# A two-layer chunk-causal encoder step on eight cores: tokens split before their norm is known, the bias table expanded in pieces, norms summed by parts

## The chip, the cores and the metric

The kernel runs on the 8 cores of one Trainium2 chip: cores 0 to 3 are one die, cores 4 to 7 the other. Cores 0 to 6 run the body that the program calls "prompt", each for its own chunk of 64 tokens of the prompt; core 7 runs the body "sample". The metric is device time in microseconds (us) of the slowest core, the median of the runs shown.

## The reference

Two layers. Each normalises its tokens, projects them once into mixer q, k, v, a memory query and a gate z, attends (stick-breaking attention in layer 0, sliding-window attention with a relative-position bias in layer 1, and in both a cross attention into 256 memory tokens), gates with silu(z), projects back, and adds the normalised result to the residual.

```python
def rmsnorm(x, g):
    xf = x.astype(jnp.float32)
    y = xf * lax.rsqrt(jnp.mean(xf * xf, axis=-1, keepdims=True) + EPS)
    return (y * g.astype(jnp.float32)).astype(x.dtype)

# layer: x <- x + RMSNorm_post(W_out @ (concat(mixer_out, mem_out) * silu(z)))
def band_bias(rel_bias, n_q, n_k):
    rel = jnp.arange(n_k)[None, :] - WINDOW - jnp.arange(n_q)[:, None]
    b = jnp.take(rel_bias, t5_bucket(rel), axis=0)
    b = jnp.transpose(b, (2, 0, 1)).reshape(SWA_KV_HEADS, SWA_GROUP, n_q, n_k)
    return b.astype(jnp.float32)
```

A token's norm is one number per token, and the gain g one number per feature. So W @ (g * x * r), with r the token's root, is (W @ (g * x)) * r: the root can be applied before the projection or behind it.

## The kernel before

**Weights.** They are stored as tiles of 128x1024 (512 KB), and a prompt core walks through 88 of them in one order: memory keys and values of layer 0 (tiles 0 to 7), values v of the first 8 heads (8 to 15), memory gate and memory query (16 to 23), key 24, the heads from tile 28 on (three tiles a head: key, query, gate), the output projection (64 to 79), memory tiles of layer 1 (80 to 87). They pass through a ring of six slots in SBUF. SyncE loads them (load_tile, L522), each as soon as TensorE has used the tile six before it; ScalarE rounds each one to fp32r (split_hi, L1136, prompt_w_hi); GpSimd (L673) or VectorE (L1404, for the tiles in the list vector_lo) forms the rest w - w_hi (prompt_w_lo). A product in layer 0 is then w_hi*h_hi + w_lo*h_hi + w_hi*h_lo, three TensorE passes (L692). Layer 1 uses plain fp32 matmuls on pairs of tiles of 1 MB, called raw here (load_raw, L573). Seven raw pairs (early_raw) are loaded among the ring tiles, the others behind the last ring tile.

**Order.** Every engine works strictly in the order of its program, and SyncE issues its DMAs in program order too: a load whose slot isn't free holds all behind it. VectorE's helper chain makes an instruction wait for the one before it.

**Opening.** The memory tokens are rounded on ScalarE (L1154) and their rests formed on VectorE (L1365). The 512 prompt tokens are normalised first: ScalarE squares them, VectorE adds the eight feature slices (sum_x, L1374 to L1377), one TensorE product with ones sums over partitions (norm_sum), ScalarE takes the root, and VectorE scales the tokens in four blocks of 128 tokens (scale_block, L1388), with a rounding on ScalarE and a rest on VectorE (rest_block, L1396) for each. Then the value products v(0, t), t = 0 to 3, can start, block by block.

**Bias.** VectorE writes 24x255 values (bias_rows), SyncE stores them to DRAM, and later one DMA from DRAM to DRAM (L607) expands them to bias_full: 24x64 rows of 768 bytes, 1152 KB. Layer 1 loads bias_full to SBUF (L640) in two DMAs.

**Heads.** For each of the 12 heads TensorE does scores, the next head's keys and queries, suffixes (they wait for sp_lo and carry_lo from VectorE), the gate z, and outputs. VectorE evacuates with add_halves (two operations), builds silu (L1505 to L1507), and the split sums up to prompt_carry_lo (L1584); GpSimd's rests of the next three tiles wait for carry_lo.

**Norms.** The output of layer 0 (8 products) is squared on ScalarE, and one TENSOR_REDUCE (sum_squares, L1348) adds the slices when the last has come; the same again for the new tokens. In layer 1 the last output product is transposed in two halves (y1t), copied, squared, reduced (L1779), summed by TensorE, and add_residual (L1352, L1632) applies gain and root in 8 operations and adds the residual in 2.

## Time and profile before

| what | us |
|---|---|
| time, median of 3 runs (494.58 to 496.34) | 495.48 |
| the profiled execution's own time | 496.29 |
| its span, core 3 (the slowest) | 494.8 |
| spans of cores 0, 1, 2 | 481.5, 488.6, 489.0 |
| spans of cores 4, 5, 6 | 491.9, 482.0, 485.9 |
| span of core 7 (sample) | 474.3 |
| TensorE busy, core 3 | 439.5 (89%) |
| VectorE busy | 281.8 (57%) |
| ScalarE busy | 183.2 (37%) |
| GpSimd busy | 154.6 (31%) |

TensorE is busy for 89% of the span, and 76% of the chain that ended last is its work; DMA has 9% of that chain and VectorE 7%. What a change is worth is therefore read at the places where TensorE stands still, and from who it waits for there.

### The profile page before, as it was taken

The page shows a single profiled execution, that of the slowest core. Times are in us where ns is not written, and L with a number is a line of the kernel's source. Part 1 is how long each engine was busy: PE and PEld are TensorE (multiplying, and loading weights), DVE is VectorE, ACT ScalarE, POOL GpSimd, SP SyncE. Part 2 cuts the span into 40 slices and gives each one's busy share as a digit, 9 for nine tenths or more (in the row PEclk, how much of TensorE's full clock was granted, in tenths as well). Part 3 has the DMA queues.
Part 4 walks back from the last instruction along what each step waited for, and adds up shares of the span by engine and source line. Part 5 has one row for each costly group of instructions (what it writes and reads, how often), then busy time and mean ns, then how long its engine had stood idle before and what let it go on. Part 6 is the DMA issues. An engine that isn't in the chain of part 4 may idle for free.

```text
span 494.8 us, 8546 instructions; the slowest of 8 cores (474.3 to 494.8 us)
## 1 busy us (share of the span) xinstructions
PE 439.5 (89%) x3054; PEld 397.8 (80%) x3054; DVE 281.8 (57%) x507; ACT 183.2 (37%) x290; POOL 154.6 (31%) x68
## 2 busy tenths in 40 slices
PE   0898899999999937999999999999876999999970
PEld 0887899998999827999999999999876998666650
DVE  1979621133885336677776677786469933364412
ACT  4763311153343142545455444552536200133300
POOL 0463743388241515444455554440000000000000
PEclk9999999999999976999999999999989999999985
DMA  6967132297023961345423433347997999999001
GB/s 182 308 220 223 56 95 112 112 274 223 7 81 123 148 202 44 145 150 198 153 93 130 131 132 127 95 166 251 321 345 237 343 311 247 301 333 325 4 0 28
DMA packets 29968, 86.27 MB, mean 174 GB/s; under 512 B 5352, under 2 KB 10016, under 8 KB 29920
## 3 DMA queue, kind: packets, MB, share of 16 engines
q1 hardware_dynamic: 28192, 85.26, 53.7%
q8 instruction: 27, 0.44, 0.4%
q10 hardware_dynamic: 1728, 0.39, 0.4%
q14 instruction: 21, 0.17, 0.1%
HBM read 82.18 MB, written 4.64 MB: 175 GB/s over the span
## 4 chain that ended last, share of the span: by engine, by line
PE 76%; DMA 9%; DVE 7%; ACT 3%; issue 2%; SPq 0%; DVEq 0%; ACTq 0%
PE ps L692 74%; DMA prompt_w_in<-weights 8%; PE ps L695 2%; DVE prompt_x_tok L1388 2%; DMA prompt_mem_tok<-mem 1%; DVE prompt_mh_lo L1365 1%; ACT prompt_mh_hi L1154 1%; ACT prompt_w_hi L1136 1%; DVE prompt_rstd L1348 1%; DVE prompt_w_lo L1404 1%; DVE prompt_h L1396 0%; DVE prompt_sig L1505 0%; ACT prompt_prob L1205 0%; DVE prompt_y L1352 0%; DVE prompt_sig L1506 0%
## 5 line engine op out<-in xcount | busy, mean ns | idle before, releaser
L673 POOL TENSOR_TENSOR prompt_w_lo<-prompt_w_in,prompt_w_hi 128x1024 fp32r<-128x1024 f32 x64 | 154.4, 2435 | 177.3 <-ACT prompt_w_hi L1136 99.6
L692 PE MATMUL ps<-prompt_h,prompt_w_hi 128*128 128x384 f32 (+1 forms) x448 | 135.9, 376 | 0.0
L1136 ACT ACTIVATE prompt_w_hi<-prompt_w_in 128x1024 fp32r<-128x1024 f32 x88 | 91.2, 1053 | 89.2 <-DMA prompt_w_in<-weights 89.2
L692 PE MATMUL ps<-prompt_h,prompt_w_lo 128*128 128x192 f32 (+1 forms) x352 | 102.1, 290 | 0.0
L692 PEld LDWEIGHTS ps<-prompt_h,prompt_w_hi 128*128 128x128 f32 x448 | 84.1, 190 | 7.3
L692 PE MATMUL ps<-prompt_w_hi,prompt_h 128*128 128x256 f32 x384 | 70.3, 284 | 2.3 <-DVE prompt_mem_v L1433 1.7
L692 PEld LDWEIGHTS ps<-prompt_h,prompt_w_lo 128*128 128x128 f32 x352 | 67.7, 192 | 4.3
L692 PEld LDWEIGHTS ps<-prompt_w_hi,prompt_h 128*128 128x128 f32 x384 | 60.2, 192 | 3.2 <-issue 3.2
L692 PE MATMUL ps<-prompt_w_lo,prompt_h 128*128 128x256 f32 x192 | 54.3, 283 | 0.0
L692 PE MATMUL ps<-prompt_u,prompt_w_hi 128*128 128x384 f32 x128 | 38.7, 371 | 5.2 <-DVE prompt_w_lo L1404 5.2
L1404 DVE TENSOR_TENSOR prompt_w_lo<-prompt_w_in,prompt_w_hi 128x1024 fp32r<-128x1024 f32 x24 | 32.5, 1367 | 13.7 <-ACT prompt_w_hi L1136 13.1
L692 PEld LDWEIGHTS ps<-prompt_w_lo,prompt_h 128*128 128x128 f32 x192 | 36.8, 192 | 0.0
L692 PE MATMUL ps<-prompt_w,prompt_h 128*64 128x256 f32 (+4 forms) x320 | 35.7, 358 | 0.0
L692 PE MATMUL ps<-prompt_u,prompt_w_lo 128*128 128x192 f32 x128 | 32.8, 256 | 0.0
L692 PEld LDWEIGHTS ps<-prompt_w,prompt_h 128*64 128x64 f32 (+1 forms) x320 | 24.2, 142 | 10.1 <-issue 1.8
L692 PE MATMUL ps<-prompt_mh_hi,prompt_w_hi 128*128 128x256 f32 x64 | 18.9, 324 | 14.2 <-ACT prompt_w_hi L1136 13.4
L692 PEld LDWEIGHTS ps<-prompt_u,prompt_w_hi 128*128 128x128 f32 x128 | 24.8, 194 | 6.0 <-issue 6.0
L1505 DVE TENSOR_SCALAR prompt_sig<-prompt_sig 128x192 f32<-128x192 f32 x12 | 18.5, 1538 | 18.9 <-ACT prompt_sig L1256 18.9
L1464 DVE COPY prompt_sb_v<-ps 128x256 f32<-128x256 f32 x24 | 9.8, 419 | 33.9 <-PE ps L692 33.3
L1253 ACT ACTIVATE prompt_sb_e<-ps 128x704 f32<-128x704 f32 x12 | 9.1, 761 | 47.9 <-PE ps L692 47.9
L692 PEld LDWEIGHTS ps<-prompt_mh_hi,prompt_w_hi 128*128 128x128 f32 x64 | 14.4, 225 | 14.4 <-issue 14.4
L692 PEld LDWEIGHTS ps<-prompt_u,prompt_w_lo 128*128 128x128 f32 x128 | 25.3, 198 | 0.0
(177 smaller groups left out, 692.2 us busy)
## 6 DMA issues: line engine op xcount, KB each, us to landing
prompt_w_in<-weights SPq DMA_DIRECT2D x88, 512.0 KB, 5.5
prompt_w<-weights SPq DMA_DIRECT2D x26, 1024.0 KB, 11.1
prompt_mem_tok<-mem SPq DMA_DIRECT2D x4, 512.0 KB, 6.3
prompt_x_tok<-x SPq DMA_DIRECT2D x4, 512.0 KB, 12.3
bias_full<-bias_rows SPq DMA_DIRECT2D x1, 1152.0 KB
prompt_bias<-bias_full SPq DMA_DIRECT2D x2, 576.0 KB, 12.9
out_mk<-prompt_mem_kT SPq DMA_DIRECT2D x2, 512.0 KB, 10.2
out_mv<-prompt_mem_v SPq DMA_DIRECT2D x2, 512.0 KB, 10.9
```

The source lines that it names most:

```text
L673: G.tensor_tensor(w_lo[:, s, :, :], w_in[:, s, :, :], w_hi[:, s, :, :].bitcast(F32), ALU.subtract).then_inc(S("w_lo_done"), 1)
L692: return nc.tensor.matmul(out, lhs, rhs, start=start, stop=True, skip_group_check=True)
L695: return nc.tensor.transpose(out, in_, ident[0:rows, 0:rows])
L1136: A(w_hi[:, w % RING, :, :], w_in[:, w % RING, :, :], ACT.Copy).then_inc(S("w_hi_done"), 1)
L1154: i = A(mh_hi[:, k, :], mt[:, k, :], ACT.Copy, scale=gains[:, 2, l, k:k + 1])
L1253: A(e[:, :], flat[:, 0:SB], ACT.Exp).then_inc(S("a_done"), 1)
L1348: V.tensor_reduce(rs[:, 0:cols], src[:, :, 0:cols].rearrange("p k n -> p n k"), AX.X, ALU.add).then_inc(S("sq_summed"), 1)
L1365: i = V.scalar_tensor_tensor(out=mh_lo[:, k, :], in0=mt[:, k, :], scalar=gains[:, 2, l, k:k + 1], in1=mh_hi[:, k, :].bitcast(F32), op0=ALU ...
L1388: i = V.scalar_tensor_tensor(out=dst[:, k, cols], in0=x_tok[:, k, cols], scalar=gains[:, 0, 0, k:k + 1], in1=ps[:, NORM_BANK, cols], op0=A ...
L1404: V.tensor_tensor(w_lo[:, s, :, :], w_in[:, s, :, :], w_hi[:, s, :, :].bitcast(F32), ALU.subtract).then_inc(S("w_lo_done_v"), 1)
L1464: done(V.tensor_copy(vtok[:, t, g * 2 * P:(g + 1) * 2 * P], ps[:, bank(name), 0:2 * P]), name)
L1505: chain(V.tensor_scalar(sigma, sigma, 1.0, None, ALU.add))
```

## The change

The diff has five parts.

1. Opening. The tokens aren't normalised ahead of the products. ScalarE rounds gain*x slice by slice (round_x), VectorE forms the rests slice by slice (rest_x, 8 operations of 128x512), and the root is multiplied in when a product is evacuated: values by a per-token scalar, keys, queries and gates by a row. add_halves has three operations for it in place of two. The sums of squares and the norm product come behind the first two value products (norm_tokens). SyncE loads tile 0 ahead of the memory tokens. VectorE forms the rests of tiles 1 to 9 (before: 1, 3, 5, 7), GpSimd that of tile 0 and all from 10 on that it had.
2. Bias. bias_full has another layout and is expanded by 12 DMAs of 96 KB (rows of 768 bytes as before), one behind every third tile from tile 20 to tile 53; the load to SBUF is one DMA of rows of 9216 bytes, ahead of raw 14 and no longer behind it, and the mask is added at its first use.
3. early_raw has 5 pairs: behind tiles 42, 46 and 50 as before, then behind 74 and 80, where before it was 74, 76, 78 and 80.
4. Norms of layer 0: the squares of output m are added when they come (sum_output), the squares of the new tokens by a tree of three additions (sum_tokens); ScalarE takes the root ahead of the rounding of tile 85.
5. Tail: the first half's transpose stands in the middle of the last product group, ScalarE squares straight from PSUM, TensorE sums the slices with products by ones, and the root is applied by two wide multiplications.

```diff
-            self.early_raw = [T_HEAD + 14, T_HEAD + 18, T_HEAD + 22] + [T_OUT0 + 2 * EARLY_OUT + 2 * i for i in range(1, 5)]
+            self.early_raw = [T_HEAD + 14, T_HEAD + 18, T_HEAD + 22] + [T_OUT0 + 2 * EARLY_OUT + 2, T_OUT0 + 2 * EARLY_OUT + 8]
...
-        self.vector_lo = [] if past else [1, 3, 5, 7] + list(range(T_OUT0 + EARLY_OUT, RING_TILES))
+        self.vector_lo = [] if past else list(range(1, T_V + 2)) + list(range(T_OUT0 + EARLY_OUT, RING_TILES))
...
+        load_tile(0)
         load_mem_half(0)
         load_mem_half(1)
-        load_tile(0)
         load_tile(1)
-        load_x(0)
         load_tile(2)
-        load_x(1)
+        load_tile(3)
         for dst, src in ((consts[:, :], a["consts"]), (sink[:, :], a["sink"]), (bt[0:NBUCKET, :], a["buckets"]), (rb[0:NBUCKET, :], a["rel_bias"])):
             sp.dma_start(dst, src).then_inc(S("consts_in"), 16)
-        load_tile(3)
         load_tile(4)
         load_tile(5)
-        load_x(2)
+        load_x(0)
         if sh.past:
-            load_x(3)
...
             if w == RING and not sh.past:
+                load_x(1)
+            if w == RING + 1 and not sh.past:
+                load_x(2)
                 load_x(3)
             if w == T_V + sh.ring + 1:
                 sp.wait_ge(S("bias_sb"), 1)
                 sp.dma_start(a["bias_rows"], bias_rows[0:SWH, :]).then_inc(S("bias_out"), 16)
-            if w == T_HEAD + sh.ring + 1:
+            t, rest = divmod(w - (T_V + sh.ring + 6), 3)
+            if rest == 0 and 0 <= t < SWT:
                 sp.wait_ge(S("bias_out"), 16)
-                sp.dma_start(a["bias_full"], bass.AP(a["bias_rows"].tensor, CHUNK - 1,
-                                                     [[REL, SWH], [-1, CHUNK], [1, KEYS]])).then_inc(S("bias_full"), 16)
+                src = bass.AP(a["bias_rows"].tensor, 2 * t * REL + CHUNK - 1, [[REL, 2], [-1, CHUNK], [1, KEYS]])
+                sp.dma_start(a["bias_full"][:, t, :].rearrange("(h q) k -> h q k", h=2), src).then_inc(S("bias_full"), 16)
...
+            if n == sh.raw_order.index(sh.bias_at):
+                sp.wait_ge(S("bias_full"), 16 * SWT)
+                sp.dma_start(bias[:, 0, :, :], a["bias_full"]).then_inc(S("bias_in"), 16)
             load_raw(n)
-            if n == sh.raw_order.index(sh.bias_at):
-
-                sp.wait_ge(S("bias_full"), 16)
-                for half in range(2):
-                    src = a["bias_full"].rearrange("(t two) q k -> two q t k", two=2)[half]
-                    sp.dma_start(bias[half * CHUNK:(half + 1) * CHUNK, 0, :, :], src).then_inc(S("bias_in"), 16)
...
+        def norm_tokens():
+            pe.wait_ge(S("ln_done"), 1)
+            pe.wait_ge(S("bias_sb"), 1)
+            pe.wait_ge(S("sq_summed"), 2)
+            mm(ps[:, NORM_BANK, 0:NK], ones, rs[:, 0:NK], True)
+            for t in range(sh.vblocks):
+                i = mm(ps[:, O_BANK, 2 * P + t:2 * P + t + 1], rs[:, t * P:(t + 1) * P], ones[:, 0:1], t == 0)
+            i.then_inc(S("sum_done"), 1)
         def head_values(g):
             s = weight_pair(t_value(g))
             for t in range(sh.vblocks):
-                if g == 0:
-
-                    pe.wait_ge(S("tok_lo"), 2 + t + 1)
                 values(("v", g, t), (h,) if sh.past else (h[:, :, 0, :], h[:, :, 1, :]), slice(t * P, (t + 1) * P), P, s)
+                if g == 0 and t == min(1, sh.vblocks - 1):
+                    norm_tokens()
...
+            if (half, c) == (1, 1):
+                multiply_group(out, p, gated, KT, False, range(0, KT // 2))
+                moved(pe, ("out1", 0))
+                turn_tiles(("y1t", 0), y_tok[:, 0, :])
+                i = multiply_group(out, p, gated, KT, False, range(KT // 2, KT))
+            else:
+                i = multiply_group(out, p, gated, c * KT, not c)
...
+        def sum_outputs(half):
+            pe.wait_ge(S("sq_done"), 6 + KT + 2 + half + 1)
+            for k in range(half * KT // 2, (half + 1) * KT // 2):
+                i = mm(ps[:, NORM_BANK, 0:NO], ones, y1_sq[:, k, :], k == 0)
+            return i
+        sum_outputs(0)
         moved(pe, ("out1", 1))
         turn_tiles(("y1t", 1), y_tok[:, 1, :])
-        for half in range(2):
-
-            pe.wait_ge(S("sq_summed"), 4 + half + 1)
-            i = mm(ps[:, NORM_BANK, 0:NO], ones, rs[:, half * NO:(half + 1) * NO], half == 0)
-        i.then_inc(S("sum_done"), 1)
+        sum_outputs(1).then_inc(S("sum_done"), 1)
...
+        def sum_output(m):
+            dve.wait_ge(S("sq_done"), 6 + m + 1)
+            i = V.tensor_tensor(rs[:, 0:NQ], y_sq[:, 0, :] if m == 1 else rs[:, 0:NQ], y_sq[:, m, :], ALU.add)
+            if m < KT - 1:
+                chain(i)
+            else:
+                i.then_inc(S("sq_summed"), 1)
+        def sum_tokens():
+            dve.wait_ge(S("sq_done"), 6 + KT + 2)
+            chain(V.tensor_tensor(y_sq[:, 0:4, :], y_sq[:, 0:4, :], y_sq[:, 4:8, :], ALU.add))
+            chain(V.tensor_tensor(y_sq[:, 0:2, :], y_sq[:, 0:2, :], y_sq[:, 2:4, :], ALU.add))
+            V.tensor_tensor(rs[:, 0:NQ], y_sq[:, 0, :], y_sq[:, 1, :], ALU.add).then_inc(S("sq_summed"), 1)
...
+        for m in range(MH):
+            mem_keys_evac(0, m)
+        dve.wait_ge(S("bias_ready"), 1)
+        V.tensor_copy(bias_rows[0:SWH, :], ps[0:SWH, O_BANK, 0:REL]).then_inc(S("bias_sb"), 1)
+        rest_x(0)
+        split_lo(6)
+        rest_x(1)
+        mem_values_evac(0, 0, 0)
+        rest_x(2)
+        mem_values_evac(0, 1, 0)
+        rest_x(3)
+        split_lo(8)
+        split_lo(9)
+        for q in range(4):
+            sum_x(q)
+        dve.wait_ge(S("rstd_done"), 2)
...
-            if sh.past:
-                done(V.tensor_scalar(dst, ps[:, b, 0:NQ], scale, None, ALU.mult), name)
-                return
-            chain(V.tensor_scalar(dst, ps[:, b, 0:NQ], scale, None, ALU.mult))
-            done(V.scalar_tensor_tensor(out=dst, in0=ps[:, b, NQ:2 * NQ], scalar=scale, in1=dst, op0=ALU.mult, op1=ALU.add), name)
+            if not sh.past:
+                chain(V.tensor_copy(dst, ps[:, b, NQ:2 * NQ]))
+                chain(V.tensor_tensor(ps[:, b, 0:NQ], ps[:, b, 0:NQ], dst, ALU.add))
+            done(V.scalar_tensor_tensor(out=dst, in0=ps[:, b, 0:NQ], scalar=scale, in1=rq, op0=ALU.mult, op1=ALU.mult), name)
...
+        dve.wait_ge(S("rstd_done"), 5)
+        for half, ks in enumerate(halves):
+            dve.wait_ge(S("y_gained"), half + 1)
+            V.tensor_tensor(y1[:, ks, :], y1[:, ks, :], rs[:, 0:NO].unsqueeze(1).broadcast_to([P, KT // 2, NO]), ALU.mult).then_inc(
+                S("norm_used"), 1)
+        for half, ks in enumerate(halves):
+            dve.wait_ge(S("norm_used"), 2 + half + 1)
+            res = x_res[:, ks, NQ - NO:NQ]
+            V.tensor_tensor(res, res, y1[:, ks, :], ALU.add).then_inc(S("x_new"), 1)
...
+        def round_x(q):
+            if sh.past:
+                return
+            act.wait_ge(S(f"x_in{q}"), 16)
+            for k in range(q * KT // 4, (q + 1) * KT // 4):
+                A(h[:, k, 0, :], x_tok[:, k, :], ACT.Copy, scale=gains[:, 0, 0, k:k + 1]).then_inc(S("tok_hi"), 1)
...
+        rstd(2, NQ)
         split_hi(RING_TILES - 3)
-        rstd(2, NQ)
         split_hi(RING_TILES - 2)
+        for half in range(2):
+            ks = slice(half * KT // 2, (half + 1) * KT // 2)
+            act.wait_ge(S("x_new"), half + 1)
+            squares(y_sq[:, ks, :], x_res[:, ks, :])
         split_hi(RING_TILES - 1)
-        act.wait_ge(S("x_new"), 2)
-        squares(y_sq[:, :, :], x_res[:, :, :])
...
+            else:
+                for k in quarter:
+                    dve.wait_ge(S("tok_hi"), KT + k + 1)
+                    V.scalar_tensor_tensor(out=h[:, k, 1, :], in0=x_tok[:, k, :], scalar=gains[:, 0, 0, k:k + 1],
+                                           in1=h[:, k, 0, :].bitcast(F32), op0=ALU.mult, op1=ALU.subtract).then_inc(S("tok_lo"), 1)
```

VectorE in the opening (prompt body), behind the sums of squares of before. x_tok are the prompt's tokens, x_sq their squares, w_lo the rests of weight tiles, h the split tokens. Before:

```order
L1404 TENSOR_TENSOR prompt_w_lo<-prompt_w_in,prompt_w_hi 128x1024
L1388 SCALAR_TENSOR_TENSOR prompt_x_tok<-prompt_x_tok,prompt_gains,ps 128x128 x16
L1396 TENSOR_TENSOR prompt_h<-prompt_x_tok,prompt_h 128x8x128
L1433 TENSOR_SCALAR prompt_mem_v<-ps,prompt_mem_rstd 128x256 x2
L1388 SCALAR_TENSOR_TENSOR prompt_x_tok<-prompt_x_tok,prompt_gains,ps 128x128 x8
L1396 TENSOR_TENSOR prompt_h<-prompt_x_tok,prompt_h 128x8x128
L1388 SCALAR_TENSOR_TENSOR prompt_x_tok<-prompt_x_tok,prompt_gains,ps 128x128 x8
L1396 TENSOR_TENSOR prompt_h<-prompt_x_tok,prompt_h 128x8x128 x2
```

And now:

```order
L1504 COPY prompt_bias_rows<-ps 24x255
L1461 SCALAR_TENSOR_TENSOR prompt_h<-prompt_x_tok,prompt_gains,prompt_h 128x512 x2
L1469 TENSOR_TENSOR prompt_w_lo<-prompt_w_in,prompt_w_hi 128x1024
L1461 SCALAR_TENSOR_TENSOR prompt_h<-prompt_x_tok,prompt_gains,prompt_h 128x512 x2
L1469 TENSOR_TENSOR prompt_w_lo<-prompt_w_in,prompt_w_hi 128x1024
L1497 TENSOR_SCALAR prompt_mem_v<-ps,prompt_mem_rstd 128x256
L1461 SCALAR_TENSOR_TENSOR prompt_h<-prompt_x_tok,prompt_gains,prompt_h 128x512 x2
L1497 TENSOR_SCALAR prompt_mem_v<-ps,prompt_mem_rstd 128x256
L1461 SCALAR_TENSOR_TENSOR prompt_h<-prompt_x_tok,prompt_gains,prompt_h 128x512 x2
L1469 TENSOR_TENSOR prompt_w_lo<-prompt_w_in,prompt_w_hi 128x1024 x2
L1497 TENSOR_SCALAR prompt_mem_v<-ps,prompt_mem_rstd 128x256 x2
L1442 TENSOR_TENSOR prompt_rstd<-prompt_x_sq 128x512
```

The sums of squares, of which the first is the last row here, stood ahead of the scaling; now seven of them stand behind all rests and behind the rests of tiles 6 to 9.

SyncE around the expansion of the bias table. w_in are ring tiles, out_v is an output of the kernel. Before:

```order
L522 DMA prompt_w_in<-weights 128x1024 x9
L607 DMA bias_full<-bias_rows 1536x1x192
L522 DMA prompt_w_in<-weights 128x1024
L614 DMA out_v<-prompt_sb_v 64x1536
L522 DMA prompt_w_in<-weights 128x1024 x6
```

And now, at the same tiles:

```order
L536 DMA prompt_w_in<-weights 128x1024 x3
L625 DMA bias_full<-bias_rows 128x1x192
L536 DMA prompt_w_in<-weights 128x1024
L631 DMA out_v<-prompt_sb_v 64x1536
L536 DMA prompt_w_in<-weights 128x1024 x2
L625 DMA bias_full<-bias_rows 128x1x192
L536 DMA prompt_w_in<-weights 128x1024 x3
```

One DMA of 1152 KB ahead of tile 36 has become twelve of 96 KB, with three tiles between one and the next.

SyncE at the end of the ring (tiles 72 to 87), with raw pairs w1_3 and on. Before:

```order
L522 DMA prompt_w_in_59<-weights 128x1024 x3
L573 DMA prompt_w1_3_99<-weights 128x2x1024
L522 DMA prompt_w_in_59<-weights 128x1024 x2
L573 DMA prompt_w1_4_100<-weights 128x2x1024
L522 DMA prompt_w_in_59<-weights 128x1024 x2
L573 DMA prompt_w1_5_101<-weights 128x2x1024
L522 DMA prompt_w_in_59<-weights 128x1024 x2
L573 DMA prompt_w1_6_102<-weights 128x2x1024
L522 DMA prompt_w_in_59<-weights 128x1024 x7
L573 DMA prompt_w1_7_103<-weights 128x2x1024
```

And now:

```order
L536 DMA prompt_w_in_60<-weights 128x1024 x3
L586 DMA prompt_w1_3_100<-weights 128x2x1024
L536 DMA prompt_w_in_60<-weights 128x1024 x6
L586 DMA prompt_w1_4_101<-weights 128x2x1024
L536 DMA prompt_w_in_60<-weights 128x1024 x7
L586 DMA prompt_w1_5_102<-weights 128x2x1024
```

The pairs w1_5 and w1_6 have moved behind the last ring tile, and w1_4 four tiles down.

## Rows read from the trace of the kernel before

**Rows 1.** The page: 40 slices of 12.4 us, TensorE's busy tenths and GB/s moved

```profile
PE   0898899999999937999999999999876999999970
GB/s 182 308 220 223 56 95 112 112 274 223 7 81 123 148 202 44 145 150 198 153 93 130 131 132 127 95 166 251 321 345 237 343 311 247 301 333 325 4 0 28
```

**Rows 2.** TensorE's waits: for whom, us in total, times, longest

```profile
PE ps L692 <- ACT prompt_w_hi L1136: 13.4, 1, 13.4
PE ps L692 <- DVE prompt_sp_lo L1578: 11.5, 1, 11.5
PE ps L692 <- DVE prompt_w_lo L1404: 7.4, 6, 2.1
PE ps L692 <- DVE prompt_rstd L1348: 3.7, 1, 3.7
```

**Rows 3.** Timeline of VectorE in the opening: start, us, instruction

```profile
19.24 2.59 DVE L1418 TENSOR_TENSOR prompt_mem_rstd<-prompt_mem_sq 128x256 f32<-128x256 f32 x1
...
29.40 1.23 DVE L1404 TENSOR_TENSOR prompt_w_lo<-prompt_w_in,prompt_w_hi 128x1024 fp32r<-128x1024 f32 x1
...
34.97 0.69 DVE L1377 TENSOR_TENSOR prompt_rstd<-prompt_rstd,prompt_x_sq 128x512 f32<-128x512 f32 x1
35.58 3.41 DVE L1404 TENSOR_TENSOR prompt_w_lo<-prompt_w_in,prompt_w_hi 128x1024 fp32r<-128x1024 f32 x1
39.31 4.22 DVE L1388 SCALAR_TENSOR_TENSOR prompt_x_tok<-prompt_x_tok,prompt_gains,ps 128x128 f32<-128x128 f32 x16 [0.33 <-ACT ps L1146]
```

**Rows 4.** Timeline of GpSimd in the opening

```profile
19.15 2.39 POOL L673 TENSOR_TENSOR prompt_w_lo<-prompt_w_in,prompt_w_hi 128x1024 fp32r<-128x1024 f32 x1 [3.36 <-ACT prompt_w_hi L1136]
...
35.36 5.88 POOL L673 TENSOR_TENSOR prompt_w_lo<-prompt_w_in,prompt_w_hi 128x1024 fp32r<-128x1024 f32 x2 [1.06 <-ACT prompt_w_hi L1136]
```

**Rows 5.** Timeline of TensorE in the opening

```profile
29.12 1.12 PE L692 MATMUL ps<-prompt_mh_hi,prompt_w_lo 128*128 128x256 f32 x8
...
53.76 0.35 PE L692 MATMUL ps<-prompt_w_hi,prompt_h 128*128 128x256 f32 x1 [1.74 <-DVE prompt_mem_v L1433]
```

**Rows 6.** Timeline of SyncE at the bias table

```profile
154.72 1.66 SPq L607 DMA_DIRECT2D bias_full<-bias_rows  x1
```

**Rows 7.** Chain that ended last, 150 to 190 us: start, us, what

```profile
160.25 19.29 DMA prompt_w_in<-weights
```

**Rows 8.** Stretches of 2 us: busy time and instructions of each engine, PEclk, DMA share

```profile
192.00:194.00 2.00, 2.00 (x9) 2.00 (x9) 0.00 (x0) 1.17 (x2) 2.00 (x2) 0.50 0.00 0
194.00:196.00 2.00, 2.00 (x15) 2.00 (x15) 0.72 (x2) 0.06 (x1) 2.00 (x2) 1.00 0.07 16
```

**Rows 9.** Timelines of GpSimd and VectorE in a head

```profile
232.91 7.05 POOL L673 TENSOR_TENSOR prompt_w_lo<-prompt_w_in,prompt_w_hi 128x1024 fp32r<-128x1024 f32 x3 [6.96 <-DVE prompt_carry_lo L1584]
...
237.23 0.36 DVE L1487 SCALAR_TENSOR_TENSOR prompt_z<-ps,prompt_z 128x192 f32<-128x192 f32 x1
238.15 1.94 DVE L1505 TENSOR_SCALAR prompt_sig<-prompt_sig 128x192 f32<-128x192 f32 x1 [0.56 <-ACT prompt_sig L1256]
```

**Rows 10.** Timelines of ScalarE and VectorE in layer 0's output stage

```profile
352.57 1.06 ACT L1136 ACTIVATE prompt_w_hi<-prompt_w_in 128x1024 fp32r<-128x1024 f32 x1 [4.84 <-DMA prompt_w_in<-weights]
...
365.00 1.06 ACT L1136 ACTIVATE prompt_w_hi<-prompt_w_in 128x1024 fp32r<-128x1024 f32 x1 [3.43 <-DMA prompt_w_in<-weights]
...
378.24 2.75 DVE L1348 TENSOR_REDUCE prompt_rstd<-prompt_y_sq 128x192 f32<-128x1536 f32 x1 [0.56 <-ACT prompt_y_sq L1263]
```

**Rows 11.** Chain that ended last, 465 to 495 us

```profile
479.27 0.38 PE ps L695 x2
...
481.29 0.42 DVE prompt_y_tok L1773
...
483.79 0.59 DVE prompt_rstd L1779
...
486.05 0.93 DVE prompt_y L1352 x5
...
487.96 0.42 DVE prompt_x_res L1632
```

260 lines of the change are left out of this document (125 added, 135 removed).

## Prediction

> **What bounds the kernel now.** I read the page's slices first [rows 1]: TensorE stands at 8 or 9 tenths in most of them, and lower in the first slice, in the fifteenth (a 3, at 173 to 186 us), around the thirtieth and in the last three. So the engine that bounds is TensorE, and the change can only win where it stands still. The list of its waits says for whom [rows 2]: 13.4 us once for the first rounded tile (the start), 11.5 us once for sp_lo (the fifteenth slice), 7.4 us in six pieces for w_lo, 3.7 us for the sum of squares of layer 0's output. Rows 3 to 5 show the opening, rows 6 to 8 the long stall, rows 9 a head, rows 10 the end of layer 0, rows 11 the tail. I go through them in this order, for core 3, the slowest, whose span is 494.8 us.
>
> **Opening.** Before, the value products of the last token block start at 53.76 [rows 5]; 24 matmuls of 0.12 us take 2.9 us, but the three blocks before it set their pace by VectorE, and the block ends near 59.5 with what stands between. I follow VectorE in the new order. The memory key products end at 29.12 + 1.12 = 30.2 [rows 5]; tile 0 now comes ahead of the memory tokens, and with it the first matmul some 2.7 us earlier (the first wait of 13.4 becomes about 10.6: two transfers of 512 KB at 345 GB/s, the best slice [rows 1], are 3.0 us), so they end near 27.7. Then VectorE does a copy (0.4), eight rests of 128x512 (0.69 each like the addition at 34.97 [rows 3], 5.5), four weight rests at 1.23 [rows 3] (4.9) and evacuations (0.9): 11.7 us. The first value product therefore has all its slices near 39.5, and two of them end near 45.3. Behind them TensorE waits for the sums of squares: seven additions of 128x512 that now stand behind all the rests. They start near 40.3, when VectorE is done. At 0.8 us each with the gap behind each (0.69 plus the chained wait) they end at 45.9, TensorE doesn't wait, and with the norm products (1.6) and two blocks (5.8) the last one ends at 53.3: 6.2 us won.
>
> That needs VectorE undisturbed, and the trace speaks against it. At 19.24 VectorE's addition of 128x256, of 0.4 us by its size, took 2.59, while GpSimd's rest ran from 19.15 for 2.39 [rows 3, 4]; at 35.58 a weight rest took 3.41 instead of 1.23 beside GpSimd's two from 35.36 for 5.88 [rows 3, 4]. Sixteen scalings with one operand in PSUM, from 39.31, went at 0.26 each while GpSimd was still at work until 41.24. The changed order has additions with both operands in SBUF just where GpSimd gets tiles 10 and 11 (the first two tiles that are its own again; their rounding is ready near 40.3). Each of its rests holds VectorE for 2.4 us: 4.8 us, the sums end at 50.7 and the last block at 58.1. TensorE then stands still for 5.4 us; after a stall of this kind the granted clock was 0.50 for a while [rows 8], so I add 0.7 and have 58.8, a gain of **0.7 us**. Bounds: 6.2 won, and 2 lost (if the clock stays low over both blocks). I take the disturbed value since rows 3 and 4 show the pair overlapping each time that both have such work.
>
> The Trainium skill, "SBUF — State Buffer", section "Who interferes with whom", says that a VectorE instruction with two SBUF inputs and a GpSimd instruction that reads SBUF share a port pair which the first one holds, and that with at most one SBUF input there is no such contention; by that rule the 2.59 against 0.4 and the undisturbed scalings are what is to be expected, and the trace agrees.
>
> **Bias table.** One DMA of 1152 KB is issued at 154.72 [rows 6], ahead of tile 36, and tile 36, issued at 160.25, lands 19.29 us later [rows 7], where the page's median for a tile is 5.5. ScalarE stands behind that tile, its sigma stands behind ScalarE, and TensorE waits 11.5 us for sp_lo [rows 2]. The stall also costs clock: in 192 to 194 us TensorE is granted 0.50 and gets 9 matmuls done, in the next two microseconds 15 at 1.00 [rows 8]; it works at half the clock from 188.68 to 194.05, which is worth about 2.2 us more (5.4 us at 9 against 15, some 40%). The twelve pieces carry 96 KB each. 19.29 - 5.5 = 13.8 us for 1152 KB is 1.15 us for each, and a head needs 13.9 us for three tiles that are 1.5 us each on the wire (512 KB at 345 GB/s): 9.3 us of slack, so one piece between three tiles is covered. In the stage of tiles 20 to 27 the ring has less slack but the page's slices there move 56 to 112 GB/s only [rows 1]. The whole **13.65 us** (11.47 in the chain and 2.2) go, on core 3. On the other cores this gap is shorter (8.5 on core 4, at most 9.6 on the rest), so core 4, with 491.9, falls less: it becomes the rival for the slowest, see below.
>
> **Heads.** add_halves takes three operations of 0.36 with gaps in place of two [rows 9], 0.46 us more before z is there. In a head VectorE's chain from the gate to carry_lo starts GpSimd's three rests (7.05 us from 232.91), and these hold VectorE's sigma (1.94 where 0.25 is its size [rows 9]) until GpSimd is done; the loop over both engines takes 14.4 us when it is held so, TensorE's head 13.9, and the loop falls back in step when it slips out. carry_lo is in time by 0.5 us. Adding 0.46 eats this: TensorE waits a little in some heads, and I take **0.6 us lost**. Bounds: nothing, and 12 heads x 0.46 = 5.5. GpSimd's 5 rests fewer don't matter here.
>
> **Output stage of layer 0.** Tiles are late: ScalarE waits 4.84 and 3.43 us for them [rows 10] and TensorE has gaps of 2.1, 0.9 and 2.0 us. Two raw pairs, 1 MB each, at 345 GB/s 3.0 us each [rows 1], go from ahead of tile 83 to behind the ring: up to 6.1 us less on the wire. Of it I take what the gaps hold, 3.9, since the ring frees a slot only with TensorE. The reduction of 2.75 us [rows 10] becomes an addition of about 0.4 (2.4 less), but VectorE has six more additions and TensorE's earlier end meets tiles 81 to 87, whose rests it does in the same queue; from there the norm product comes at about 376.9 where it was at 381.1. **4.3 us won**, bounds 2 (only the reduction) and 8 (both in full). The raw pairs that now land later have cover: layer 1 is TensorE-bound from 400 to 479, and the last pair lands about 16 us before its use.
>
> **Tail.** Now: last product group ends at 479.27, transpose 0.38, copy, square, reduction, only then y_tok at 481.29, transpose, copy, square, reduction 0.59 at 483.79, product, root at 485.3 to 486, eight scalings from 486.05, last addition at 487.96 for 0.42 [rows 11]. New: the first transpose is inside the group, so y_tok is at 479.6, transpose to 480.7, square from PSUM to 481.2, four products with ones to 481.9, root to 482.5, two wide multiplications (0.42 each with gaps) and two additions: the last ends at about 484.1 instead of 488.38. **4.2 us won**, bounds 3 and 5.
>
> **Sum.** -0.7 - 13.65 + 0.6 - 4.3 - 4.2 = -22.2, span 472.6. The profiled execution took 496.29 with this span, 1.5 us more, and was 0.8 above the median: 472.6 + 1.5 - 0.8 = 473.3. Core 4 by the same terms, with 8.5 + 2 for the bias gap: 491.9 - 0.7 - 10.5 + 0.6 - 4.3 - 4.2 = 472.8. Two cores of the same length leave the slowest a little above either: **473.5 us**.
>
> **The rivals.**
> A. Forecast, 473.5. Chance 0.50.
> B. The sums of squares escape GpSimd (its tile 10 is late or its order is another), 5.5 us more won: 468. For it: the overlap hangs on one microsecond in the opening, and cores differ. Chance 0.22.
> C. The heads become bound by the loop of VectorE and GpSimd: 0.46 us in each of 12 heads, 5.5 in all instead of 0.6: 478.4, in the range 476 to 482 with a smaller gain at the output stage. For it: 0.46 against the slack of 0.5. Against: sigma gives back time when it escapes [rows 9]. Chance 0.20.
> D. The change doesn't do what it says: tile 36's stall was ScalarE's or the ring's and not the big DMA's; then 13.65 stay and the time is 487. Against: the landing of that tile [rows 7]. Chance 0.04.
> E. Slower than before: a DMA from DRAM to DRAM costs a fixed time on the queue whatever its size. Each of the 12 pieces then holds the tiles behind it for p us. Up to 9.3 us a head covers it; beyond, TensorE waits 12 times (p - 9.3). The gains of 22 are eaten from p = 11.1; at p = 13.8, what the big one cost, it is 473.5 + 12 x 4.5 = 527. Against it: pieces of 768-byte rows in proportion are 1.15 us. Chance 0.04.
>
> **How the numbers follow.** About 0.3% (1.5 us) is what a measurement of this kernel tells from no change. Faster by more than that: A, B, C and D, 0.95 with a little off for terms that fail together; within it 0.01; slower 0.04, E. The range reaches from B, with its own spread of 3, to C: 465 to 480.5.
>
> **What would show each step.** Opening: in the changed profile, TensorE waits for sq_summed (the norm product of 512 columns behind the second value block) for about 5 us, and some of VectorE's seven additions take 2.4 us or more while GpSimd works; B shows them all at 0.7 and no wait. Bias: no tile lands over 8 us after its issue between 100 and 230 us, no wait over 3 us for sp_lo, and PEclk stays at 9 in those slices; D shows the old stall. Heads: TensorE's waits for carry_lo or sp_lo come to under 1 us in sum; C shows ten or more of them. Output stage: the norm product of layer 0 near 377 less the 14 won before it. Tail: 4.8 us from the last product of out1 to the last addition, where it was 9.1. The prediction is wrong if a resource that I haven't seen under load takes over: the slowest core changes from 3 to another whose gap was small, or the twelve pieces delay tiles.

## The result, and the profile after

The changed kernel took 491.39 us (median of four timings) against 495.65 before. Two of the four, 533.96 and 493.43, fell in a slower state of the chip, with a lower granted clock on some cores, and the ratio of 0.9874 (95% interval 0.9839 to 0.9909) leaves them out. The forecast was 473.5 us with a range of 465 to 480.5. The direction was right and the size was wrong: 1.3% in place of 4.5%, and the time lies outside the range.

The runs below were timed on several chips, each beside the kernel before, whose median there was 495.18 to 499.18 us. Runs of different chips are therefore compared by their ratio to it, and their microseconds only roughly.

The spans of the cores say at once where to look. Core 3, on which the whole sum was made, fell from 494.8 to 473.4, by 21.4 us where 22.2 were forecast. But the slowest core is now core 5, which had 482.0 in the profile before and has 486.6. So the list of spans is the first view of the kernel after:

```profile
core 1: 486.3 us, clock 0.975
core 2: 485.6 us, clock 0.976
core 3: 473.4 us, clock 0.982
core 4: 476.2 us, clock 0.984
core 5: 486.6 us, clock 0.975
```

A profile is one execution. In the executions of the kernel before that are on record each of cores 0 to 5 has spans from about 477 to over 495 us, and each of them is the slowest in some; core 3 of the changed kernel has 473.4 here, and 482.8 and 487.1 in two others. What follows compares one profile with one profile, and the causes are taken from the runs.

TensorE's waits on core 5 after (for whom, us in total, times, longest), to be read beside [rows 2]:

```profile
PE ps L707 <- ACT prompt_mh_hi L1204: 11.3, 1, 11.3
PE ps L707 <- DVE prompt_w_lo L1469: 6.3, 6, 1.5
PE ps L707 <- POOL prompt_w_lo L688: 6.1, 1, 6.1
PE ps L707 <- DVE prompt_rstd L1445: 4.1, 1, 4.1
PE ps L710 <- DVE prompt_z_tok L1765: 1.6, 1, 1.6
PE ps L707 <- DVE prompt_rstd L1407: 1.3, 1, 1.3
```

The long waits for sp_lo (11.5 us on core 3) are gone on every core; 0.3 to 0.4 us are left. Three waits stand out beside the list of before: 6.1 us for a rest of GpSimd, 4.1 for the sums of the token squares (L1445), and 1.6 for z_tok in layer 1. The first is on cores 0, 1, 2, 5 and 6 (2.5, 5.4, 5.6, 6.1 and 4.0 us), with 0.6 on core 4 and nothing on core 3; the other two are on all of them. The chain that ended last on core 5 shows what the first is made of (start, us, what):

```profile
96.83 0.33 SPq L536
...
97.25 0.71 SPq L625
...
98.06 12.40 DMA prompt_w_in<-weights
...
110.54 1.06 ACT prompt_w_hi L1179
...
111.74 2.36 POOL prompt_w_lo L688
...
114.23 10.83 PE ps L707 x58
```

SyncE issues tile 20 (L536), then the first of the twelve pieces of the bias table (L625), then tile 21, and this tile lands 12.40 us later. The tiles behind it land late too; the medians from issue to landing of the tiles issued between 94 and 118 us, on core 5 and then on core 3, are

```profile
prompt_w_in<-weights SPq DMA_DIRECT2D x7, 512.0 KB, 12.0
prompt_w_in<-weights SPq DMA_DIRECT2D x10, 512.0 KB, 6.0
```

It is the picture of [rows 6] and [rows 7], 60 us earlier in the program and on a DMA of 96 KB in place of 1152. The stall takes clock with it, in stretches of 2 us of core 5 (busy time and instructions of TensorE, its weight loads, VectorE, ScalarE, GpSimd; then PEclk, DMA share, GB/s):

```profile
108.00:110.00 2.00, 0.12 (x2) 0.00 (x0) 1.08 (x3) 0.00 (x0) 0.00 (x0) 1.00 0.33 76
...
112.00:114.00 2.00, 0.00 (x0) 0.00 (x0) 0.00 (x0) 1.65 (x3) 2.00 (x1) 0.50 1.03 387
114.00:116.00 2.00, 1.77 (x7) 1.80 (x8) 0.00 (x0) 0.78 (x2) 2.00 (x2) 0.50 0.44 164
```

To see the terms apart I cut the span of two cores at the same instructions of TensorE in both traces (us; the last column runs to VectorE's last addition):

| stretch | core 3 before | core 3 after | core 5 before | core 5 after |
|---|---|---|---|---|
| start to the first gate product behind the values | 94.14 | 95.14 | 92.96 | 96.59 |
| to the first head's carry_lo product (tiles 20 to 28) | 70.12 | 69.82 | 70.05 | 77.81 |
| eleven heads on | 166.28 | 155.10 | 157.34 | 155.11 |
| to the last output product | 41.05 | 33.84 | 37.85 | 37.83 |
| to the norm product | 9.55 | 8.77 | 10.34 | 8.77 |
| to the start of layer 1 | 19.49 | 19.41 | 20.73 | 19.41 |
| to the last addition | 87.75 | 84.24 | 86.06 | 84.30 |
| sum | 488.38 | 466.32 | 475.33 | 479.82 |

In these two profiles core 5 had little of the old bias stall to lose (2.9 us of idle time for sp_lo), and it pays 3.6 us in the opening and 7.8 us at tiles 20 to 28.

### The profile page after: what moved, and what is told of

Same layout as the page of the kernel before. It is cut to its first block, busy times and chain, and to the rows that moved or that the text cites. A ratio compares the mean times of both kernels' runs of the same rounds, so it can differ in the third digit from the quotient of the medians.

```text
span 486.6 us, 8724 instructions; the slowest of 8 cores (465.3 to 486.6 us)
## 1 busy us (share of the span) xinstructions
PE 443.0 (91%) x3074; PEld 400.0 (82%) x3074; DVE 287.9 (59%) x522; ACT 183.3 (38%) x298; POOL 140.8 (29%) x63
## 4 chain that ended last, share of the span: by engine, by line
PE 67%; DVE 16%; DMA 6%; issue 5%; ACT 3%; SPq 1%; DVEq 1%; POOL 0%; ACTq 0%; POOLq 0%
PE ps L707 65%; DMA prompt_w_in<-weights 5%; DVE prompt_w_lo L1469 2%; DVE prompt_sig L1565 1%; PE ps L710 1%; DMA prompt_mem_tok<-mem 1%; DVE prompt_sig L1566 1%; DVE prompt_x_sq L1444 1%; DVE prompt_sb_e L1625 1%; DVE prompt_sp_lo L1638 1%; DVE prompt_carry L1642 1%; DVE prompt_mh_lo L1434 1%; ACT prompt_prob L1382 1%; ACT prompt_mh_hi L1204 1%; DVE prompt_bias L1745 1%
## 5 line engine op out<-in xcount | busy, mean ns | idle before, releaser
L688 POOL TENSOR_TENSOR prompt_w_lo<-prompt_w_in,prompt_w_hi 128x1024 fp32r<-128x1024 f32 x59 | 140.6, 2411 | 190.4 <-ACT prompt_w_hi L1179 111.5
L707 PE MATMUL ps<-prompt_w_hi,prompt_h 128*128 128x256 f32 x384 | 72.4, 290 | 0.0
L707 PEld LDWEIGHTS ps<-prompt_w_hi,prompt_h 128*128 128x128 f32 x384 | 62.1, 198 | 0.4 <-issue 0.4
L1469 DVE TENSOR_TENSOR prompt_w_lo<-prompt_w_in,prompt_w_hi 128x1024 fp32r<-128x1024 f32 x29 | 35.4, 1246 | 9.9 <-ACT prompt_w_hi L1179 9.7
L707 PE MATMUL ps<-prompt_u,prompt_w_hi 128*128 128x384 f32 x128 | 37.5, 363 | 3.3 <-DVE prompt_w_lo L1469 3.3
L707 PEld LDWEIGHTS ps<-prompt_w_lo,prompt_h 128*128 128x128 f32 x192 | 38.1, 198 | 0.0
L1524 DVE TENSOR_SCALAR prompt_sb_v<-ps,prompt_token_rstd 128x256 f32<-128x256 f32 x24 | 11.4, 482 | 44.0 <-PE ps L707 37.9
L1565 DVE TENSOR_SCALAR prompt_sig<-prompt_sig 128x192 f32<-128x192 f32 x12 | 26.9, 2242 | 6.5 <-ACT prompt_sig L1316 6.5
L707 PE MATMUL ps<-prompt_mh_hi,prompt_w_hi 128*128 128x256 f32 x64 | 16.9, 322 | 11.3 <-ACT prompt_mh_hi L1204 11.3
L707 PEld LDWEIGHTS ps<-prompt_mh_hi,prompt_w_hi 128*128 128x128 f32 x64 | 12.8, 207 | 12.1 <-issue 11.4
```

Source lines behind the costliest of these rows:

```text
L688: G.tensor_tensor(w_lo[:, s, :, :], w_in[:, s, :, :], w_hi[:, s, :, :].bitcast(F32), ALU.subtract).then_inc(S("w_lo_done"), 1)
L707: return nc.tensor.matmul(out, lhs, rhs, start=start, stop=True, skip_group_check=True)
L1469: V.tensor_tensor(w_lo[:, s, :, :], w_in[:, s, :, :], w_hi[:, s, :, :].bitcast(F32), ALU.subtract).then_inc(S("w_lo_done_v"), 1)
L1524: done(V.tensor_scalar(vtok[:, t, g * 2 * P:(g + 1) * 2 * P], ps[:, bank(name), 0:2 * P], rs_tok[:, t:t + 1], None, ALU.mult), name)
L1565: chain(V.tensor_scalar(sigma, sigma, 1.0, None, ALU.add))
```

## The experiments

The theory: the first piece of the bias table delays the tiles behind it (theory P). The rivals: the loads of all cores come together because the opening has changed (Q), or a piece costs a stall wherever it stands (R).

**1. All pieces later.** Behind tiles 32 to 65.

```diff
-            t, rest = divmod(w - (T_V + sh.ring + 6), 3)
+            t, rest = divmod(w - (T_V + sh.ring + 18), 3)
```

> The changed kernel with all twelve pieces of the bias table twelve ring tiles later (behind tiles 32 to 65, before 20 to 53), nothing else. Theory P: the first pieces, in the dense stage of tiles 20 to 26, hold the tiles behind them on cores 0, 1, 2, 5 and 6; then here TensorE's wait for a rest of GpSimd (2.5 to 6.1 us in the changed kernel) is gone on every core, tiles 21 to 24 land within 6.5 us of their issue (12 us on core 5 now), and the time is 479 to 482. Rival Q: the tiles land late there because the changed opening brings the loads of all cores together, whatever the pieces do; then the wait stays and the time is 488 to 491. Rival R: the pieces cost a stall wherever they stand; then it moves into the heads and the time is 485 or more.

Measured: 481.55 us, ratio to the kernel before 0.9696 (0.9664 to 0.9727). The wait for GpSimd's rest is gone on every core, tile 21 lands within 5.6 us of its issue on each, and in the critical chain of core 5 the stretch is one piece of TensorE's work:

```profile
84.88 40.15 PE ps L707 x274
```

P holds, Q and R fall: twelve pieces in the heads cost no wait that the list shows. There they aren't slow either: the tile behind a piece lands 3.0 to 6.7 us after its issue, on all prompt cores. So it isn't the slack of the heads that hides a slow piece; the same piece is slow at one place and quick at the other.

**2. Only the first piece away.** Behind tile 56; the second and third stay behind tiles 23 and 26.

```diff
+            if w == T_V + sh.ring + 42:
+                t, rest = 0, 0
+            elif t == 0:
+                rest = 1
```

> The changed kernel with only the first of the twelve pieces moved, from behind tile 20 to behind tile 56; the second stays behind tile 23, the third behind tile 26. Theory P as a matter of place: the second and third piece still stand in the dense stage, so a part of the stall is left, 483 to 487. Theory P as a matter of the first piece alone (its first use of that path is slow): the stall is gone, 479 to 482. Rival Q: 488 to 491.

Measured: 482.27 us, ratio 0.9715 (0.9683 to 0.9747), the same as run 1 within the intervals. Nothing is left of the stall: no core waits for a rest of GpSimd. One piece of twelve, 96 KB, was the whole of it.

**3. Only the first piece early.** It stays behind tile 20, the other eleven stand behind tiles 35 to 65.

```diff
-            t, rest = divmod(w - (T_V + sh.ring + 6), 3)
+            t, rest = divmod(w - (T_V + sh.ring + 18), 3)
+            if w == T_V + sh.ring + 6:
+                t, rest = 0, 0
+            elif t == 0:
+                rest = 1
```

> The changed kernel with the first piece of the bias table left behind tile 20 and the other eleven twelve tiles later, on all cores. If a single piece at that place makes the stall, tiles 21 to 24 land 9 to 12 us after their issue on most cores, TensorE waits 3 to 6 us for GpSimd's rest and the time is 487 to 491. If it takes the pieces behind 23 and 26 as well (three in the dense stage), it is 480 to 483.

Measured: 494.54 us, ratio 0.9899 (0.9812 to 0.9986): over the expected 487 to 491, on a chip where the kernel before took 499.18, and by the ratio the same as the changed kernel. The stall is back with a single piece: TensorE waits 7.3, 8.8, 6.9 and 5.0 us on cores 0, 1, 2 and 5. Chain of core 0:

```profile
97.54 0.71 SPq L629
...
98.36 13.59 DMA prompt_w_in<-weights
```

**4 and 5. Whose piece.** The late places on core 7 alone, then on cores 0 to 6 alone.

```diff
-            t, rest = divmod(w - (T_V + sh.ring + 6), 3)
+            t, rest = divmod(w - (T_V + sh.ring + (18 if sh.past else 6)), 3)
```

> The changed kernel with the pieces late on core 7 alone (the sample body); cores 0 to 6 have theirs behind tiles 20 to 53 as in the change. If the stall comes from each core's own first piece, it stays: 487 to 491. If it comes from core 7's pieces, which run from 65 us on and last up to 15 us each, it is gone: 480 to 483.

> The converse: pieces late on cores 0 to 6, and on core 7 as in the change. If the stall comes from each core's own first piece, it is gone: 480 to 483. If it comes from core 7's pieces, it stays: 487 to 491.

Measured: 491.74 us, ratio 0.9818 (0.973 to 0.9907), with the early pieces on the prompt cores (here core 3 has the stall too, 5.9 us, and a span of 490.5); 483.4, ratio 0.9688 (0.9619 to 0.9756), with them on core 7 only. Both are 0.4 to 0.7 us above what was expected, on the same chip as run 3. It is the pieces of the prompt cores and not those of core 7. Which prompt core is hit differs from profile to profile: that core 3 escaped in the profile of the changed kernel is luck. Whether a core is hit by its own piece or by another prompt core's isn't separated, since all seven have theirs at the same tile.

**6. One tile later.** The single early piece behind tile 21.

```diff
-            if w == T_V + sh.ring + 6:
+            if w == T_V + sh.ring + 7:
```

> As the kernel with the single early piece, but with that piece one tile later, behind tile 21 (the others behind tiles 35 to 65). If any piece in the stage of tiles 20 to 26 ahead of the first burst makes the stall, 487 or more again. If only the place between tiles 20 and 21 does it (the two that follow a pause of the queue), it is 480 to 484, as with the first piece behind tile 23.

Measured: 491.55 us, ratio 0.9895 (0.9862 to 0.9929). The same stall, now on tile 22 (it lands 10.2 to 15.2 us after its issue on cores 0 to 5, tile 21 at most 6.3).

**7, 8 and 9. What in the piece.** All pieces late, and behind tile 20 an extra DMA of 96 KB from DRAM to DRAM that nothing needs: 24 rows of 4096 bytes; 128 rows of 768 bytes read one behind the other; and the same 128 rows, but each beginning 4 bytes before the last, as in a piece, read from the weights.

```diff
+            if w == T_V + sh.ring + 6:
+                sp.wait_ge(S("bias_out"), 16)
+                sp.dma_start(dst, src).then_inc(S("bias_full"), 16)
...
+ 7: src = bass.AP(a["weights"].tensor, 0, [[KT * P, 24], [1, KT * P]])
+ 8: src = bass.AP(a["weights"].tensor, 0, [[KEYS, P], [1, KEYS]])
+ 9: src = bass.AP(a["weights"].tensor, CHUNK - 1, [[REL, 2], [-1, CHUNK], [1, KEYS]])
```

> All twelve pieces twelve tiles later, and behind tile 20 a DMA of the same 96 KB from DRAM to DRAM that nothing needs (24 rows of 4096 bytes, from the weights into bias_full, which the real pieces overwrite later). If a transfer from DRAM to DRAM holds the queue there whatever its rows, the stall is back: 487 or more. If it is the 128 rows of 768 bytes, it is 480 to 484.

> As the last, with the extra DMA in 128 rows of 768 bytes, read in order from the weights and written with the strides of a piece. If the number of small rows makes the stall, 487 or more. If it is the source (bias_rows, read in overlapping rows, each 4 bytes before the last), it is 480 to 484.

> All twelve pieces late, and behind tile 20 an extra DMA that nothing needs, with the rows of a piece (2 times 64 rows of 768 bytes, each beginning 4 bytes before the last), but read from the weights. If overlapping rows by themselves hold the queue, the stall is back: 487 or more. If it takes the table bias_rows, written 34 us before, it is 480 to 484.

Measured: 482.33 (0.9718, 0.9687 to 0.9749), 482.95 (0.9754, 0.9716 to 0.9791) and 489.77 us (0.9879, 0.9789 to 0.997). TensorE's waits on core 4, first with rows one behind the other, where GpSimd's rest isn't among them:

```profile
PE ps L710 <- DVE prompt_w_lo L1472: 6.8, 6, 1.8
PE ps L710 <- DVE prompt_rstd L1448: 4.5, 1, 4.5
PE ps L713 <- DVE prompt_z_tok L1768: 1.6, 1, 1.6
```

and with overlapping rows:

```profile
PE ps L710 <- DVE prompt_w_lo L1472: 5.4, 6, 1.4
PE ps L710 <- DVE prompt_rstd L1448: 4.6, 1, 4.6
PE ps L710 <- POOL prompt_w_lo L691: 4.1, 1, 4.1
```

So neither a DRAM to DRAM transfer as such nor its number of small rows makes the stall. A small cost of the ordered rows isn't excluded: 0.9754 (0.9716 to 0.9791) stands beside 0.9696 (0.9664 to 0.9727) in run 1, and core 2 waits 1.4 us for GpSimd. The way the rows of a piece are read makes it, and they needn't be in the table; in run 9 TensorE waits 1.0 to 4.1 us for GpSimd's rest on cores 0 to 5. What it is in that way stays open: the rows of run 9 overlap, run backwards, lie within 2 KB, and hardly one begins at a multiple of 256 bytes, while in run 8 every one does; no run has one of these without the others. In the trace the 768-byte packets of the ordered rows start within 1.4 us of each other on every prompt core, those of the overlapping ones within 3.0 to 6.4 us.

**10 to 13. Which piece, and where.** The sixth piece alone behind tile 20, the first alone behind 23, the second alone behind 23 and behind 20, by the edit of run 3 with other numbers:

```diff
-                t, rest = 0, 0
+                t, rest = 5, 0
```

> As the kernel with the single early piece behind tile 20, but that piece is the sixth (heads 10 and 11 of the table) and no longer the first. If any piece at that place makes the stall, 487 or more. If it is the first piece's own rows in DRAM, 480 to 484.

> The first piece behind tile 23, the others late. If the place behind tiles 20 and 21 is what counts, 480 to 484, as with the second piece there. If it is the first piece's own rows, or the first piece to run alone that early, 487 or more.

> The twin of the kernel with the first piece behind tile 23: the second piece stands there alone, the others late. If the piece itself matters (the second was harmless behind tile 23 when the third followed behind 26), 480 to 484. If it is the company (a piece alone there is slow, one that others follow is not), 487 or more, as with the first piece there.

> The second piece alone behind tile 20, the others late. If the second piece is harmless anywhere, 480 to 484; if every piece behind tile 20 makes the stall, as the first and the sixth do, 487 or more.

| early piece | behind tile | us | ratio and interval |
|---|---|---|---|
| first | 20 | 494.54 | 0.9899 (0.9812 to 0.9986) |
| sixth | 20 | 488.87 | 0.9858 (0.9788 to 0.9928) |
| second | 20 | 489.03 | 0.9822 (0.9749 to 0.9895) |
| first | 23 | 488.86 | 0.9855 (0.9781 to 0.9928) |
| second | 23 | 482.42 | 0.9712 (0.9645 to 0.978) |

Every piece that was tried behind tile 20 makes the stall. Behind tile 23 the first does and the second doesn't. Why the second is harmless there stays open: neither place nor piece alone explains the five rows. The intervals of the rows with a stall don't rank them.

One rival is left untested: that the pieces of several cores get in one another's way. The traces give it some weight. In run 3 the piece is issued first on cores 3, 6 and 4 (95.6 to 97.0 us, each by its own core's clock), and there tile 21 lands after 6.0 to 6.7 us; on cores 0, 1, 2 and 5 (97.5 to 100.3) it takes 11.3 to 15.1 us, and the packets of the piece start over 7.1 to 10.4 us where those of the first piece of run 1, behind tile 32, take 2.1 to 2.3. In run 10, with the sixth piece, the two earliest cores have 5.9 us and the four latest 10.0 to 11.1. In run 6 the order fails: core 5 issues first and has 13.8. No run gives the early piece to one prompt core alone.

**14. GpSimd out of the way.** The rests of tiles 10 and 11 go to VectorE, behind the seven additions of the token squares; the pieces stay as in the change.

```diff
-        self.vector_lo = [] if past else list(range(1, T_V + 2)) + ...
+        self.vector_lo = [] if past else list(range(1, T_V + 4)) + ...
...
         for q in range(4):
             sum_x(q)
+        split_lo(T_V + 2)
+        split_lo(T_V + 3)
```

> The changed kernel with the rests of tiles 10 and 11 on VectorE, behind the seven additions of the token squares, so that GpSimd has no work beside them. If GpSimd's rests hold two of the additions (2.71 and 2.60 us in place of 0.69 on core 3), all seven take 0.7 here, TensorE's wait for the sums goes from 4.5 to about 0.5 us, its clock isn't cut behind it, and the value products of the opening end 5 to 8 us earlier: 482 to 485 if the stall at tile 21 stays. If the sums are late for another reason (ScalarE's squares), nothing changes: 488 to 491.

Measured: 483.87 us, ratio 0.9764 (0.972 to 0.9808), against 0.9874 (0.9839 to 0.9909) without the edit, though the stall behind tile 20 is still there (4.6 us on core 3). VectorE on core 3 in the changed kernel, four of the seven additions:

```profile
40.58 0.69 DVE L1444 TENSOR_TENSOR prompt_x_sq<-prompt_x_sq 128x512 f32<-128x512 f32 x1 [0.17 <-DVE prompt_rstd L1442]
41.38 2.71 DVE L1445 TENSOR_TENSOR prompt_rstd<-prompt_rstd,prompt_x_sq 128x512 f32<-128x512 f32 x1
44.25 2.60 DVE L1444 TENSOR_TENSOR prompt_x_sq<-prompt_x_sq 128x512 f32<-128x512 f32 x1 [0.17 <-DVE prompt_rstd L1445]
46.96 0.69 DVE L1445 TENSOR_TENSOR prompt_rstd<-prompt_rstd,prompt_x_sq 128x512 f32<-128x512 f32 x1
```

beside GpSimd there:

```profile
40.81 5.50 POOL L688 TENSOR_TENSOR prompt_w_lo<-prompt_w_in,prompt_w_hi 128x1024 fp32r<-128x1024 f32 x2 [29.67 <-ACT prompt_w_hi L1179]
```

and VectorE with the edit:

```profile
43.32 0.69 DVE L1445 TENSOR_TENSOR prompt_rstd<-prompt_rstd,prompt_x_sq 128x512 f32<-128x512 f32 x1
44.18 0.69 DVE L1444 TENSOR_TENSOR prompt_x_sq<-prompt_x_sq 128x512 f32<-128x512 f32 x1 [0.17 <-DVE prompt_rstd L1445]
```

The two additions of 2.71 and 2.60 us stand beside GpSimd's rests as the instructions of 2.59 and 3.41 us did in [rows 3] and [rows 4]. TensorE at the norm products in the changed kernel:

```profile
49.46 2.04 PE L707 MATMUL ps<-prompt_rstd,prompt_consts 128*128 128x512 f32 x2 [4.46 <-DVE prompt_rstd L1445]
51.30 1.71 PE L707 MATMUL ps<-prompt_consts,prompt_rstd 128*128 128x1 f32 x8
```

and with the edit:

```profile
47.48 1.10 PE L707 MATMUL ps<-prompt_rstd,prompt_consts 128*128 128x512 f32 x2 [0.51 <-DVE prompt_rstd L1445]
48.41 0.95 PE L707 MATMUL ps<-prompt_consts,prompt_rstd 128*128 128x1 f32 x8
```

The wait of 4.46 us becomes 0.51, and the norm products take 1.9 us in place of 3.5 because the clock isn't cut: after the wait the granted clock of core 3 is 0.50 in 50 to 56 us, as two rows show (the second is 58 to 60 us):

```profile
52.00:54.00 2.00, 2.00 (x10) 2.00 (x11) 0.00 (x0) 0.84 (x2) 0.00 (x0) 0.50 0.00 0
...
58.00:60.00 2.00, 2.00 (x19) 2.00 (x19) 0.45 (x1) 0.00 (x0) 2.00 (x2) 1.00 0.03 8
```

The first gate product comes at 89.61 us in place of 95.14 on core 3.

**15. Both.** Pieces late and the rests of tiles 10 and 11 on VectorE.

> Both edits together: pieces twelve tiles later and the rests of tiles 10 and 11 on VectorE. If the two costs are separate, the gains add: 471 to 475. If the earlier end of the opening only meets the ring's transfers (tiles come at their own pace), the second gain is given back and it is 478 to 482.

Measured: 475.49 us, ratio 0.9576 (0.9543 to 0.9609). Beside run 1, which has the late pieces alone, it is 6.1 us less, and all prompt cores lie between 467.4 and 473.9: the two costs are separate. It missed the expected 471 to 475 by half a microsecond.

**16. The bias term alone.** The kernel before with its one DMA of 1152 KB in twelve pieces behind tiles 32 to 65.

```diff
-            if w == T_HEAD + sh.ring + 1:
+            t, rest = divmod(w - (T_V + sh.ring + 18), 3)
+            if rest == 0 and 0 <= t < SWT:
                 sp.wait_ge(S("bias_out"), 16)
-                sp.dma_start(a["bias_full"], bass.AP(a["bias_rows"].tensor, CHUNK - 1,
-                                                     [[REL, SWH], [-1, CHUNK], [1, KEYS]])).then_inc(S("bias_full"), 16)
+                sp.dma_start(a["bias_full"][2 * t:2 * t + 2], bass.AP(a["bias_rows"].tensor, 2 * t * REL + CHUNK - 1,
+                                                     [[REL, 2], [-1, CHUNK], [1, KEYS]])).then_inc(S("bias_full"), 16)
```

> The kernel before with one thing changed: its one DMA of 1152 KB is replaced by twelve of 96 KB behind tiles 32 to 65, in the old layout. The bias term of the prediction by itself: core 3 loses its wait of 11.5 us and some 2 us at half the clock, so its span falls from 494.8 to about 481; the other prompt cores lose their shorter gaps (1.8 to 9.6 us) and end at 477 to 483. Time 482 to 485. If pieces in the heads cost something, each head's period grows over 13.9 us and it is 487 or more.

Measured: 485.56 us, ratio 0.9717 (0.965 to 0.9784). That is 0.6 us above what was expected, again on the chip of run 3. Core 3 is at 482.6 in place of 494.8, 12.2 less, and its eleven intervals between heads are 13.83 us in the mean, ten of 13.91 and a last one of 13.0 as where nothing disturbs them in the kernel before: in the heads the pieces cost nothing. The stretch of eleven heads is 152.1 us where it was 166.28.

**17. The raw pairs.** Run 15 with early_raw as before the change.

```diff
-[T_OUT0 + 2 * EARLY_OUT + 2, T_OUT0 + 2 * EARLY_OUT + 8]
+[T_OUT0 + 2 * EARLY_OUT + 2 * i for i in range(1, 5)]
```

> The fastest version so far (pieces twelve tiles later, rests of tiles 10 and 11 on VectorE, 475.5) with raw pairs behind tiles 74, 76, 78 and 80 as before the change, not 74 and 80. The prediction's term for the output stage by itself: two pairs of 1 MB are ahead of the last tiles again, and layer 1 starts 3 to 6 us later: 478 to 481. If the pairs don't matter, it stays at 475.5.

Measured: 479.13 us, ratio 0.9668 (0.9618 to 0.9719), 3.6 us more than run 15, and some 4.6 by the two ratios, as the chips differ. Layer 1 starts 2.8 us later in the mean of the seven prompt cores (381.6 against 378.8). TensorE's wait for w_lo on core 3 in run 15:

```profile
PE ps L707 <- DVE prompt_w_lo L1469: 5.5, 5, 1.9
```

and in this one:

```profile
PE ps L707 <- DVE prompt_w_lo L1469: 8.4, 7, 2.6
```

**18. The mask.** The wait of 1.6 us for z_tok is on every prompt core. VectorE on core 5 of the changed kernel in layer 1:

```profile
421.17 0.42 DVE L1765 COPY prompt_z_tok<-ps 128x256 f32<-128x256 f32 x1 [2.86 <-PE ps L707]
421.53 0.42 DVE L1760 COPY prompt_q<-ps 128x256 f32<-128x256 f32 x1
421.87 2.55 DVE L1745 TENSOR_TENSOR prompt_bias<-prompt_bias,prompt_key_mask 128x2304 f32<-128x2304 f32 x1
```

The mask addition of 2.55 us was moved to the first s step, where all that follows waits behind it on VectorE; it fits into the 2.86 us of idle time just before. Run 15 with that:

```diff
             elif st == "z1":
+                if not masked:
+                    masked.append(mask_bias())
                 projected(dve, name)
...
             elif st == "s":
-                if c == 0:
-                    mask_bias()
+                if not masked:
+                    masked.append(mask_bias())
```

> The fastest version so far (pieces twelve tiles later, rests of tiles 10 and 11 on VectorE; 475.5) with the mask of the bias added ahead of the first z_tok copy, where VectorE is idle for 2.9 us, and no longer in the first s step, ahead of the transposes that wait for z_tok. If the 2.55 us addition there is what TensorE's new wait of 1.6 us for z_tok comes from, the wait goes and the time is 473.5 to 474.5. If the bias table lands later than that place (16.8 us after its issue), the wait only changes its name: 475.5.

Measured: 472.81 us, ratio 0.954 (0.9513 to 0.9567), a little better than expected. By the ratios it is 1.8 us less than run 15, and the two intervals overlap; the traces are clearer. From the start of layer 1 to its last output product every prompt core takes 77.8 us, where in run 15 it is 79.3 on three of them and 80.9 to 82.5 on the other four. Core 3 of run 15 shows where more than the wait was lost: TensorE is busy for 3.05 us of 420 to 425 us, at a mean granted clock of 0.76, and at 0.56 in the five microseconds behind; in run 18 the clock is 1.00 in both stretches.

The wait for z_tok is down to 0.5 us:

```profile
PE ps L710 <- DVE prompt_z_tok L1770: 0.5, 1, 0.5
```

This version, with the change's own parts and three corrections (pieces twelve tiles later, two rests on VectorE, the mask one step earlier), beats both kernels.

## Why the prediction missed, point by point

**Bias table: the step that failed.** The step was "so one piece between three tiles is covered", with "In the stage of tiles 20 to 27 the ring has less slack but the page's slices there move 56 to 112 GB/s only". The price in it was wrong: 1.15 us a piece is an average over the 1536 rows of one large DMA. Tile 21 behind a single piece landed 12.40 us after its issue on core 5, where without a piece it takes 4.5 to 5.6 us (run 1). The row was misread: tiles 20 to 27 are issued from 94 to 108 us, and the slices of [rows 1] there move 112, 274 and 223 GB/s; the 56 to 112 are those before. And the slack of 9.3 us is that of the heads. At tile 21 it can be read off the cores of the changed kernel: a landing after 5.7 us costs TensorE nothing, one after 6.8 costs 0.6, one after 8.8 costs 2.5 and one after 12.4 costs 6.1, so some 6.2 us are covered. There 1.15 us on top of the usual five would just about have passed; the price decided. Run 2 shows that removing that one piece gives back the whole difference, a ratio of 0.9715 in place of 0.9874. Rival E had the mechanism, a piece that holds SyncE's tiles, but its bound of 9.3 us belongs to the heads, its price was the same at all twelve places, and it got a chance of 0.04. What was right: the old stall was the large DMA's. Run 16 takes 14.2 us from the stretch of the heads on core 3, against 13.65 forecast.

**The sum on one core.** The sum was made for the slowest core of one profile and then for core 4. The shorter gaps of the other cores were named, but no sum was made for them. Core 5 had 2.9 us of the old wait there, so anything new of 5 us or more puts it first. And the lengths of the gap belong to the execution: any of cores 0 to 5 can be the slowest. That core 3 fell by 21.4 us where 22.2 were forecast is luck as well: it escaped the new stall, and its terms were -1.0 in the opening (lost), 11.2 in the heads, 8.0 in the output stage and 3.5 in layer 1.

**Opening.** Forecast 0.7 won on core 3, measured 1.0 lost there, 3.6 on core 5 and 1.6 in the mean of the seven. The collision was forecast as it came: the wait for the sums at 4.46 us against "about 5", additions of 2.71 and 2.60. By "Who interferes with whom" in the Trainium skill's "SBUF — State Buffer" these are two additions with two SBUF inputs that a GpSimd rest holds, and run 14 agrees: with GpSimd idle they take 0.69. The prediction gives that section's rule for a single SBUF input without its exception, the two-port modes, and a single input is no safeguard here: the sigma scaling of the heads has one, and takes 2.45 us beside a rest of GpSimd and 0.25 in the last head, where GpSimd is idle. The norm products were mis-sized: eight one-column and two wide ones at half the clock took 3.5 us and not 1.6, and the blocks behind them ran at a clock of 0.50 as well. Rival B's gain of 5.5 us beside the forecast is what run 14 and run 15 show (6.1 us in the time).

**Heads.** Forecast 0.6 us lost, measured 3.0: eleven intervals make 155.10 us where the undisturbed ones of run 16 make 152.1. Most of them are 14.05 us, and so is the last one, which took 13.0 before. The sigma scaling, 1.54 us in the mean before, is now held in nearly every head (shortest, median and longest in ns on core 3):

```profile
L1565 DVE TENSOR_SCALAR prompt_sig<-prompt_sig x12: 246/2450/2461, 169.8 to 324.4; 128x192 f32<-128x192 f32 x12
```

and the chain of core 3 runs through it to carry_lo and so to TensorE:

```profile
254.05 2.46 DVE prompt_sig L1565
...
262.94 0.57 DVE prompt_carry_lo L1644
...
263.65 1.42 PE ps L707 x8
```

So the loop over VectorE and GpSimd sets the pace, as rival C said, at 0.27 us a head in the mean and not 0.46. That the third operation of add_halves is what closes the loop is argued from this chain; no run takes it out. The sign that was named for it, ten or more waits for carry_lo, didn't come: the list has three, of 0.9 us in all.

**Output stage.** Forecast 4.3, measured 8.0 on core 3 and 1.6 on core 5 (from carry_lo of the last head to the norm product), 4.7 in the mean of the seven. Run 17 gives 3.6 to 4.6 us of the time to the raw pairs.

**Tail.** Forecast 4.2. From the end of the last product group to the last addition it was 9.11 us with the first transpose behind it; on core 3 it is 5.3 us, from 461.0 to 466.3, and the forecast had 4.8:

```profile
459.12 2.91 PE ps L707 x24
...
462.89 1.09 PE ps L707 x8
...
465.90 0.42 DVE prompt_x_res L1846
```

The 24 products of the first line are the last 16 of the group, which end at 461.0, and the first eight that sum squares. The transpose of 0.37 us has only moved into the group, so 3.4 are won. The mask wait of 1.6 us, a step of part 2 of the change that the prediction didn't cost at all, stands against it until run 18. From the start of layer 1 to the last addition core 3 wins 3.5 us.

**The rest of the gap.** Without the stall (run 1) the time is 481.55, still 8 us over the forecast. Cut at the same places, core 3 of run 1 against core 3 before gives:

| stretch | forecast | run 1 |
|---|---|---|
| opening | 0.7 won | 2.8 lost |
| heads, bias stall and third operation together | 13.05 won | 11.4 won |
| output stage | 4.3 won | 4.2 won |
| layer 1 and tail | 4.2 won | 3.5 won |

That is 5.8 us. Another 1.9 us is that core 3, at 478.8, isn't the slowest: core 1 has 480.7.

## What to carry to other kernels

Price a transfer that is split into pieces at the place of each piece, by how often the queue behind it is due there, and don't carry over a mean from one large transfer. When a stall has a different length on each core, and on the same core from one execution to the next, sum the change for all cores: the gain on the slowest is only worth what the next one leaves. An engine's instruction that moves in the order has to be costed even if it is long off the path: what is queued behind it may be on it.

## What the runs showed of the hardware that was not expected

A DRAM to DRAM DMA of 96 KB whose 768-byte source rows overlap (2 times 64 rows, each 4 bytes before the last) can hold back the tiles of the queue behind it: tile 21 landed up to 15.1 us after its issue (run 3, core 1), against 4.5 to 5.6 us without it (run 1). The same number of rows one behind the other cost little or nothing (ratio 0.9754 against 0.9696), and a piece in the heads left the tile behind it at 3.0 to 6.7 us. That it depends on the moment, and on the piece behind tile 23, is shown but not explained; overlap, direction and the alignment of the rows aren't separated, nor is it tested whether the cores' pieces disturb one another.
